# Norms ahead of the DeltaNet: row scaling on ScalarE, modulation on turned columns, and six weight loads moved

**Profiler page.** One profiled execution on the slowest core, in us unless ns is written; L12 is line 12 of the kernel. 1 busy time (PEld: TensorE's weight loads), 2 busy tenths in 40 slices (PEclk: granted clock), 3 DMA queues, 4 the chain that ended last, 5 costly groups with the idle time before them and its releaser, 6 DMA issues. The chain is left out here.

```text
span 906.5 us, 15495 instructions
## 1 busy us (share of the span) xinstructions
PE 743.4 (82%) x5225; PEld 433.2 (48%) x5225; DVE 477.1 (53%) x1089; ACT 316.8 (35%) x776; POOL 298.7 (33%) x702
## 2 busy tenths in 40 slices
PE   0978769999999078999999999999898546999950
PEld 0645335555554013645576665766655233555520
DVE  0038654433334593543767677776754753443326
ACT  0231321222222215644557565575641121222211
POOL 0000112434334100275354746548450012434330
PEclk9999988999999559995999999999997857999985
DMA  9999999999791699475351433513120299999912
GB/s 241 388 382 389 419 408 407 407 409 361 290 407 64 253 389 272 158 248 174 83 146 42 117 90 79 147 42 117 42 59 1 83 403 387 405 405 406 379 66 111
DMA packets 107239, 219.34 MB, mean 242 GB/s; under 512 B 28293, under 2 KB 63437, under 8 KB 102817
## 3 DMA queue, kind: packets, MB, share of 16 engines
q1 hardware_dynamic: 98207, 200.39, 61.6%
q0 software_dynamic: 8224, 15.76, 4.6%
q10 hardware_dynamic: 740, 2.32, 0.9%
HBM read 212.09 MB, written 17.33 MB: 253 GB/s over the span
## 5 line engine op out<-in xcount | busy, mean ns | idle before, releaser
L1232 PE MATMUL banks<-h_cols,weight_ring 128*128 128x512 f32 (+1 forms) x384 | 160.8, 539 | 0.7
L1209 POOL TENSOR_TENSOR arena<-arena 128x60 f32<-128x60 f32 (+24 forms) x248 | 81.9, 330 | 125.0 <-DMA arena<-blocks 106.2
L1211 POOL TENSOR_TENSOR arena<-arena 128x60 f32<-128x60 f32 (+24 forms) x248 | 83.5, 337 | 19.4
L901 POOL DMA_INDIRECT y_of_tokens<-arena,place_now x42 | 46.7, 1111 | 128.8 <-ACT arena L793 128.8
L745 PE MATMUL banks<-arena 128*64 128x512 f32 x352 | 85.2, 605 | 3.0 <-DVE arena L837 3.0
L1232 PEld LDWEIGHTS banks<-h_cols,weight_ring 128*128 128x128 f32 x384 | 66.5, 195 | 34.9 <-issue 31.9
L873 POOL DMA_INDIRECT arena<-h_of_tokens,row_now x50 | 53.0, 1060 | 82.7 <-DVE token_of_slot L713 38.7
L287 PE MATMUL banks<-weight_ring,c_cols 128*32 128x512 f32 x368 | 51.5, 675 | 30.8 <-DMA weight_ring<-in_w_mod_dram 30.8
L763 PE MATMUL banks<-weight_ring,arena 128*64 128x256 f32 x576 | 67.6, 388 | 0.9 <-DVE arena L825 0.9
L829 DVE TENSOR_TENSOR arena<-arena,banks 128x128 f32<-128x128 f32 x42 | 12.1, 287 | 104.2 <-ACT arena L798 99.3
L798 ACT ACTIVATE arena<-banks 128x128 f32<-128x128 f32 x42 | 11.6, 277 | 144.1 <-PE banks L763 121.6
(11 more groups left out here) (290 smaller groups left out, 1377.8 us busy)
## 6 DMA issues: line engine op xcount, KB each, us to landing
weight_ring<-in_w_mod_dram SPq DMA_DIRECT2D x46, 1024.0 KB, 10.0
weight_ring<-in_dn_w_in_dram SPq DMA_DIRECT2D x32, 512.0 KB, 7.1
weight_ring<-in_w_gate_dram SPq DMA_DIRECT2D x13, 1024.0 KB
weight_ring<-in_w_up_dram SPq DMA_DIRECT2D x13, 1024.0 KB
weight_ring<-in_w_down_dram SPq DMA_DIRECT2D x13, 1024.0 KB
arena<-in_w_gate_dram SPq DMA_DIRECT2D x7, 1024.0 KB
arena<-in_w_up_dram SPq DMA_DIRECT2D x7, 1024.0 KB
arena<-in_w_down_dram SPq DMA_DIRECT2D x7, 1024.0 KB
```

What stands on the lines that cost most here:

```text
L901: pool.indirect_dma_start(y_halves, bass.IndirectOffsetOnAxis(m.place_now[:, u:u + 1], 0), v.y_tile[u], None, bounds_check=last_row, oob_i ...
L1209: then(pool.tensor_tensor(part, U[:, 0:q, j:j + 1].to_broadcast([P, q, BLK - 1 - j]), M[:, j, j + 1:BLK].unsqueeze(1).to_broadcast([P, q, ...
L1211: ins = pool.tensor_tensor(U[:, 0:q, j + 1:BLK], U[:, 0:q, j + 1:BLK], part, ALU.subtract)
L1232: mm = pe.matmul(bank(6 + j % 2)[:, 0:CTX + SEQ - n0], head_w[h % 2][:, j, k, :], m.hT[:, k, n0:CTX + SEQ], start=(k == 0), stop=(k == KD ...
```

**Timings so far.**

- measured, median of 3 (lowest to highest): 907.65 us (904.01 to 908.26)
- profiled execution, its own time / span: 908.33 us / 906.5 us
- PE busy: 743.4 us (82%)
- DVE busy: 477.1 us (53%)
- ACT busy: 316.8 us (35%)
- DMA: 219.34 MB, mean 242 GB/s

**Task.**

```python
def post_norm(x, y, gate, g, b):
    return layer_norm(DEEPNORM_ALPHA * x + gate * y, g, b)
...
for i in range(DEPTH):
    ml = modulation(c, w_mod[i], b_mod[i])       # six vectors of 1024, for latent tokens
    mc = modulation(c_ctx, w_mod[i], b_mod[i])   # and for context tokens
    hx = x * (1 + ml[1]) + ml[0]
    hc = ctx * (1 + mc[1]) + mc[0]
    # layer 0: pooling; layer 1: DeltaNet, whose first step is h @ w_in
    ...
    x = post_norm(x, moe(...), ml[5], ln_g[i, 1], ln_b[i, 1])      # and the same for ctx
```

**Patch.** VectorE keeps the mix, the gate, the sum and the statistics; it then makes two numbers per row, the reciprocal deviation and minus the mean times it. ScalarE applies them to the row tile in one pass. Scale and shift are turned into columns by 16 small matmuls behind the experts, and are applied while a turned tile is taken out of PSUM: per half of a tile eight passes over 128 x 64, by ScalarE for six halves and by VectorE for two. The exponential of `a_neg` moves ahead of the gates. The first load of unit 6 is issued behind expert 12, the next five behind expert 13, the last two where the whole unit stood.

```diff
+        def dve_row_scale(dve, n):
+            dve.wait_ge(s("ln_std"), c + 1)
+            dve.reciprocal(v.mean_var[:, n, 2:3], v.std[:, n:n + 1]).then_inc(s("ln_rstd"), 1)
+            dve.wait_ge(s("ln_rstd"), c + 1)
+            dve.scalar_tensor_tensor(out=v.std[:, n:n + 1], in0=v.mean_var[:, n, 0:1], scalar=-1.0, in1=v.mean_var[:, n, 2:3],
+                                     op0=ALU.mult, op1=ALU.mult).then_inc(s("ln_centred"), 1)
+        def act_row_scaled(act, n):
+            act.wait_ge(s("ln_centred"), c + 1)
+            act.activation(m.h[:, n, :], m.x[:, n, :], ACT.Identity, scale=v.mean_var[:, n, 2:3], bias=v.std[:, n:n + 1]
+                           ).then_inc(s("in1_h"), 1)
...
+        def sp_mod_behind_experts(sp):
+            for e, i0, i1 in ((12, 0, 1), (13, 1, 6)):
+                nt, tb = expert_count(sp, e)
+                sp.wait_ge(s(L0.tag + "hidden"), tb + nt + 1)
+                sp_mod(sp, 6, i0, i1)
...
+        def pe_mod_rows_turned(pe):
+            pe.wait_ge(s("ln_folded"), 8)
+            for a, which in enumerate((SCALE1, SHIFT1)):
+                for c in range(KD):
+                    at = 2 * (a * KD + c)
+                    mm = pe.matmul(bank(4)[:, at:at + 2], mod_vec(which)[:, c * P:(c + 1) * P], v.ident[:, 0:P:HALF], ...)
+            mm.then_inc(s("dn_setup_mm"), 1)
...
         def pe_dn_setup(pe):
...
-                    pe.wait_ge(s("dn_hT"), 2 * (n - 1))
+                    pe.wait_ge(s("dn_hT"), 2 * (n - 1) if n < 6 else 12)
...
+        def act_dn_columns(act, t, half):
+            act.wait_ge(s("columns"), 3 + QUAD + 2)
+            act.wait_ge(s("dn_turned"), 2 * t + half + 1)
+            for g in range(2):
+                for k in range(4):
+                    to, of, gain, base = turned_column(t, half, k, g)
+                    ins = act.activation(to, of, ACT.Identity, scale=gain, bias=base)
+                ins.then_inc(s("dn_hT"), 1)
+        def dve_dn_columns(dve, t, half):
...
+                    ins = dve.tensor_scalar(to, of, gain, base, ALU.mult, ALU.add)
...
         def act_dn_setup(act):
-            for n in range(2 * MT):
...
-                for seg, c in ((CTX, 0), (0, HALF)):
-                    act.copy(m.hT[:, 4 * half:4 * half + 4, seg + t * HALF:seg + (t + 1) * HALF], src[:, :, c:c + HALF]
...
+            act.activation(a_neg, a_neg, ACT.Exp).then_inc(s("soft_step"), 1)
             act.wait_ge(s("dn_gates"), 2)
             act.activation(soft, gates, ACT.Abs).then_inc(s("soft_step"), 1)
...
-            act.activation(a_neg, a_neg, ACT.Exp).then_inc(s("soft_step"), 1)
...
 (queue)
             sp_moe(sp, L0)
+            sp_mod_behind_experts(sp)
             sp_back(sp, L0)
-            sp_mod(sp, 6)
+            sp_mod_bias(sp, 6)
+            sp_mod(sp, 6, 6, KD)
...
 (ScalarE)
-            act_moe_norms(act, L0, "ln0b_")
+            act_back(act, L0, 0)
+            act_back(act, L0, 1)
+            for t in range(MT):
+                act_std(act, "ln0b_", t)
+                if t + 2 < MT:
+                    act_back(act, L0, t + 2)
+                act_row_scaled(act, t)
+                if t > 0:
+                    act_dn_columns(act, t - 1, 0)
+                if 0 < t < MT - 1:
+                    act_dn_columns(act, t - 1, 1)
+            act_dn_columns(act, MT - 1, 0)
...
 (TensorE)
             pe_moe(pe, L0)
+            pe_mod_rows_turned(pe)
...
 (VectorE)
             for t in range(MT):
-                dve_sum(dve, "ln0b_", t, t, lambda n: v.back[:, n, 0, :], lambda n: dve_back(dve, L0, n), mod_vec(GATE2))
-                dve_centred(dve, "ln0b_", t, t, m.h[:, t, :], mod_vec(SCALE1))
-                dve_scaled(dve, "ln0b_", t, m.h[:, t, :], mod_vec(SHIFT1), "in1_h")
+                dve_back(dve, L0, t)
+                if t > 0:
+                    dve_row_scale(dve, t - 1)
+                dve_sum(dve, "ln0b_", t, t, lambda n: v.back[:, n, 0, :], lambda n: None, mod_vec(GATE2))
+                if t == 0:
+                    dve.wait_ge(s("dn_setup_mm"), 1)
+                    for a, cols in enumerate((v.scale_cols, v.shift_cols)):
+                        dve.tensor_copy(cols, bank(4)[:, a * 2 * KD:(a + 1) * 2 * KD]).then_inc(s("columns"), 1)
+            dve_row_scale(dve, MT - 1)
+            dve_dn_columns(dve, MT - 2, 1)
+            dve_dn_columns(dve, MT - 1, 1)
```

More of the change, by code:

```diff
@@ L267, in sp_mod @@
                              ).then_inc(s(mod_loaded(n)[0]), 16)
-                if i == 0:
+                if i == 0 and u != 6:
                     sp_mod_bias(sp, u)
@@ L366, in dve_centred @@
             dve.reciprocal(v.mean_var[:, n % 4, 2:3], v.std[:, n % 4:n % 4 + 1]).then_inc(s("ln_rstd"), 1)
+        def dve_row_scale(dve, n):
+            c = LN_BASE["ln0b_"] + n
+            dve.wait_ge(s("ln_std"), c + 1)
[4 more added lines that the diff above has]
+        def act_row_scaled(act, n):
+            c = LN_BASE["ln0b_"] + n
+            act.wait_ge(s("ln_centred"), c + 1)
+            act.activation(m.h[:, n, :], m.x[:, n, :], ACT.Identity, scale=v.mean_var[:, n, 2:3], bias=v.std[:, n:n + 1]
+                           ).then_inc(s("in1_h"), 1)
         def dve_scaled(dve, tag, n, to, b, done):
@@ L1971, in dve_step @@
                     beside_recur(st)
+        def pe_mod_rows_turned(pe):
[3 more added lines that the diff above has]
+                    at = 2 * (a * KD + c)
+                    mm = pe.matmul(bank(4)[:, at:at + 2], mod_vec(which)[:, c * P:(c + 1) * P], v.ident[:, 0:P:HALF],
+                                   start=True, stop=True)
+            mm.then_inc(s("dn_setup_mm"), 1)
         def pe_dn_setup(pe):
@@ L2006, in pe_dn_cumulate, with turned_column @@
             pe.transpose(bank(5)[0:W_TAB, 0:P], gc_signed, v.ident).then_inc(s("dn_setup_mm"), 1)
-        def act_dn_setup(act):
-            for n in range(2 * MT):
-                t, half = divmod(n, 2)
-                act.wait_ge(s("dn_turned"), n + 1)
-                src = m.ps[:, 6 + n % 2, :].rearrange("p (k n) -> p k n", k=4)
-                for seg, c in ((CTX, 0), (0, HALF)):
-                    act.copy(m.hT[:, 4 * half:4 * half + 4, seg + t * HALF:seg + (t + 1) * HALF], src[:, :, c:c + HALF]
-                             ).then_inc(s("dn_hT"), 1)
-            act.wait_ge(s("dn_setup_mm"), 1)
+        def turned_column(t, half, k, g):
+            c = 4 * half + k
+            seg = (CTX, 0)[g] + t * HALF
+            return (m.hT[:, c, seg:seg + HALF], m.ps[:, 6 + half, k * P + g * HALF:k * P + (g + 1) * HALF],
+                    v.scale_cols[:, 2 * c + g:2 * c + g + 1], v.shift_cols[:, 2 * c + g:2 * c + g + 1])
@@ new lines, in act_dn_columns @@
+        def act_dn_columns(act, t, half):
[7 more added lines that the diff above has]
+        def dve_dn_columns(dve, t, half):
+            dve.wait_ge(s("columns"), 3 + QUAD + 2)
+            dve.wait_ge(s("dn_turned"), 2 * t + half + 1)
+            for g in range(2):
+                for k in range(4):
+                    to, of, gain, base = turned_column(t, half, k, g)
+                    ins = dve.tensor_scalar(to, of, gain, base, ALU.mult, ALU.add)
+                ins.then_inc(s("dn_hT"), 1)
@@ L2017, in act_dn_setup @@
+        def act_dn_setup(act):
+            act.wait_ge(s("dn_setup_mm"), 2)
             act.copy(taps[:, 0:CONV_ROWS], bank(5)[:, 0:CONV_ROWS]).then_inc(s("dn_setup_rows"), 1)
-            act.wait_ge(s("dn_setup_mm"), 2)
+            act.wait_ge(s("dn_setup_mm"), 3)
             act.copy(abT, m.ps[:, 3, :]).then_inc(s("dn_setup_rows"), 1)
+            act.activation(a_neg, a_neg, ACT.Exp).then_inc(s("soft_step"), 1)
             act.wait_ge(s("dn_gates"), 2)
             act.activation(soft, gates, ACT.Abs).then_inc(s("soft_step"), 1)
-            act.wait_ge(s("soft_step"), 1)
+            act.wait_ge(s("soft_step"), 2)
@@ L2023, in act_dn_setup @@
             act.activation(soft, soft, ACT.Exp, scale=-1.0).then_inc(s("soft_step"), 1)
-            act.wait_ge(s("soft_step"), 2)
+            act.wait_ge(s("soft_step"), 3)
             act.activation(soft, soft, ACT.Ln, bias=1.0).then_inc(s("soft_step"), 1)
-            act.activation(a_neg, a_neg, ACT.Exp).then_inc(s("soft_step"), 1)
         def act_dn_exps(act):
-            act.wait_ge(s("dn_setup_mm"), 5)
+            act.wait_ge(s("dn_setup_mm"), 6)
             act.copy(gcT, bank(5)[0:W_TAB, 0:P]).then_inc(s("dn_setup_rows"), 1)
@@ L2053, in dve_dn_setup @@
             dve.wait_ge(s("dn_small"), 16 * 5)
-            dve.wait_ge(s("dn_setup_mm"), 3)
+            dve.wait_ge(s("dn_setup_mm"), 4)
             ab = by_tile(bank(4)[:, 0:TT * 2 * NV])
@@ L2065, in dve_dn_setup @@
             then(dve.tensor_scalar(lnb, gates[:, W_TAB:2 * W_TAB], -1.0, None, ALU.mult))
-            dve.wait_ge(s("dn_setup_mm"), 4)
+            dve.wait_ge(s("dn_setup_mm"), 5)
             three = bank(3)[:, 0:3 * W_TAB].rearrange("p (a t c) -> p a t c", a=3, t=TT)
```

**Outcome.** The edit cost 0.66% of the run time.

The change makes the kernel slower: 913.59 us median of ten runs (909.43 to 916.14) against 907.50 (903.25 to 910.59), ratio 1.0066 with a 95% interval of 1.0049 to 1.0084, about 6 us. The profiled execution took 910.88 us, the second fastest of the ten, so its trace shows less than the full loss.

The account below looks back on a forecast made before the run. VectorE was taken to bound the kernel after the experts, with ScalarE tighter after the change. 907.65 us, less 6.8 for the earlier setup, plus 1.5 for TensorE's clock, gave about 902 us, range 897.5 to 907.5.

Parts of the forecast that it names:

- to be complete 6.8 us earlier than before: Ahead of the DeltaNet's setup: ScalarE's groups and the last transposes end at about 337, 6.8 us before 343.85.
- ScalarE paces them: Between experts and setup: with four row passes and 48 of the 64 column passes, ScalarE becomes the tighter engine.
- VectorE's rounds shrink from 8.06 us to 5.6 to 5.8: VectorE's four rounds after the experts: two 1.28 us passes leave each, some 0.4 us of tiny ones return; sums end near 330.
- a column pass of 128x64 costs 0.2 to 0.25 us: ScalarE's copies out of PSUM: estimated beside 0.31 us for a 128x256 copy; eight take 1.6 to 2.0 us.
- the turns can start near 321 us: TensorE's transposes after unit 6: its last two loads, issued at 310, should land near 320.
- the later rise of the clock costs 1.5 us: TensorE around the setup: sparser work before it makes the granted clock rise later, charged at 1.5 us.
- the earlier table load "should not show": ScalarE's table load for the gates: hidden, since the projection ahead of them keeps TensorE busy; no time charged.
- moving six loads does no harm: Six of unit 6's eight loads go where the DMA engines stand at 13%; no time charged.
- The way in which it might have ended slower: Column passes cost a 128x256 copy or more, clock low into projection, last experts' gathers held up: about 912 us; chance 0.07.

**Why the prediction was wrong.**

**Main cause.** The forecast was 902 us and the result 913.59, a miss of 11.6 us. Most of it lies in the columns, the turned rows that the DeltaNet's setup reads. They were to be complete 6.8 us earlier than before, and they came 0.8 us later (37.86 us after VectorE's first mix of the experts' rows, 37.08 before): 7.6 us. ScalarE paces them, as the prediction said, but its 48 small column passes began 3.1 us late and cost 0.30 us each, as much as passes of four times the size. With all small passes, VectorE's too, replaced by plain copies, four per tile, the time from the first of them to the complete columns fell from 19.86 to 11.46 us.

So the gain did not come; two more terms made a loss of it. One is TensorE's clock: ScalarE hands out the turns in small portions, so TensorE enters the setup at 1.2 GHz (granted 0.50) where it had 2.4. With matmuls that nobody reads put into its waits, the changed kernel fell from 913.59 to 910.31 us, though these made the columns 1.2 us later; if that delay counts in full, the clock is worth about 3.3 + 1.2 = 4.5 us. This is a rough estimate: the single traces give from 1.9 us (the change) to 5.4 (the exponential put back), and 6.0 comes out if the hold-up by the fill is taken as 2.7 us. The other term, 1.0 us, is a table load that the change puts on the chain ahead of the first convolution (9.49 us from the cumulated sums to the first matmul behind it, 8.50 with the exponential put back). With the middle estimate the loss against the kernel before is 0.8 + 4.5 + 1.0, about 6.3 us for 6.1 measured; that it closes so well is in part luck.

**That VectorE's rounds shrink from 8.06 us to 5.6 to 5.8: right, and then spoiled.** The prediction's own terms, less two passes of 1.28 us and plus 0.4, give 5.9; the first three rounds took 5.4 to 5.5 us. Then VectorE waited 5.35 us for the third tile's root and 2.16 us for the fourth's, since ScalarE's root of the variance stands in its program behind sixteen column passes. VectorE's saved passes became VectorE's waits.

**That a column pass of 128x64 costs 0.2 to 0.25 us: too low, the first step that failed.** I scaled from a 128x256 copy at 0.31 us. Measured are 0.30 us, 4.83 us for sixteen: a quarter of the elements at the price of the whole. For 48 passes on ScalarE that is 14.6 us instead of 10 to 12. The columns, forecast for about 337 us, were complete at 344.80: 3.1 us of these 7.8 us are the late start (324.94 for 321.8), and 4.7 lie behind it, most of them in these passes. The Trainium skill states in "ScalarE: Activation LUTs", section "What ACT_TABLE_LOAD costs", that an ACTIVATE takes 186 ns and 0.833 ns more for each element, and that each per-partition pointer for scale or bias adds about 93 ns; worked out for 64 elements with both that is an estimate of 425 ns. The trace agrees, with a median of 423 ns for one such pass; back to back they come every 0.30 us.

**That the turns can start near 321 us: late by 2.7 us.** TensorE's program has the last two steps of unit 6, a product of the conditioning vectors with their weights, ahead of the turns, and their two loads, issued at 312 instead of 310, were used at 319.3 and 321.9 us; the turns began at 323.7. ScalarE, the engine that paced the rest, stood still for 4.16 us. Turning the first tile ahead of these two steps brought the columns 4.25 us forward and the kernel to 908.38 us, as fast as before the change.

**That the later rise of the clock costs 1.5 us: right in kind, too small.** In the profiled execution the stretch from the setup's first matmul to the cumulated sums took 12.60 us instead of 10.74, 16.31 with the first tile turned early and 16.15 with the exponential of `a_neg` put back, both with the same column passes, and 10.69 with the unread matmuls in TensorE's waits. In the first of these the charge of 1.5 us nearly holds (1.9 more), in the others it falls short by some 4 us. With the exponential put back nothing differs from the change ahead of the point at which the clock was already lower, so the price varies between executions. This is also why the traces must not be compared by their spans alone.

**That the earlier table load "should not show": wrong.** The saved load ahead of the gates was indeed hidden by the projection. But the table is now the logarithm's when the decays' exponentials come, and that load is on the chain: 1.28 us at 360.37, 1.0 us of it lost.

**That moving six loads does no harm: right.** Behind experts 12 and 13, from 280 to 290 us, the DMA engines went from a share of 0.13 to 0.90, and TensorE stayed busy throughout. Alone, the move leaves the kernel at 907.78 us, no gain and no loss.

**The way in which it might have ended slower** (each column pass at the price of a 128x256 copy or more, the clock low into the projection, and the gathers held up, 912 us) named the price of a pass and the clock. The gathers were not held up and the passes cost 0.30 us, not 0.37, so that its 912 us lie so near the result is partly luck. Rated at 7 in 100 it was rated too low: that a pass's price falls with its size was not shown by any row I used.

**What stays open.** The clock's share is bounded by one filled kernel, and that fill delayed the columns; a fill that doesn't was not tried. Its rounds also ran somewhat slower, with the kernel before at 908.67 us instead of 907.50. The early turn of the first tile took 5.2 us off the median where its trace shows 4.25, and together with the fill and the exponential put back it took off no more (908.09 us); how the terms share the loss is therefore not settled. Roots placed ahead of the column passes in ScalarE's program were not tried either.

**What to carry to other kernels.**

Before work is cut into many small instructions on an engine that is "free", price one by the shortest rows of that engine, not by a fraction of a long one, and check in program order what else (here the roots) will stand behind it. If the pieces feed TensorE, ask what its clock will be when the next dense stage begins: feeding it in portions can cost more there than an earlier start brings. In the slowest run with the first tile turned early the columns came 3.5 us earlier than before the change, and the stretch behind them took 5.6 us longer. When functions of ScalarE are reordered, follow the table to the next function that needs another one, not only to the one that was moved.

**What the runs showed of the hardware.**

Matmuls that nobody reads made the kernel faster: with 43 of them its median was 3.3 us lower, and the granted clock at the setup was 1.00 instead of 0.50. The clock also goes with the spread between executions: of ten of the changed kernel the fastest (909.43 us) had a mean granted clock of 0.906 and the slowest (916.14 us) one of 0.897. A column pass of 128x64 with scale and bias took 0.30 us on ScalarE, as long as a plain copy of 128x256 (1.23 / 4 = 0.31 us). On ScalarE a table load and the instruction behind it started 1.30 us apart (360.37 to 361.67), and the chain to the convolution was no more than 0.99 us longer for it.
